# The first tile of gathered tokens taken before the expert choice is over, and eight weight units passed tile by tile

**Profiler page.** How to read it: one execution, slowest core, us unless ns; L and a number is a source line. 1 busy time by engine, 2 the same in 40 slices (tenths; PEclk the granted TensorE clock), 3 DMA queues, 4 the chain that set the end, 5 groups by cost and what they waited for, 6 DMA issues and landing times.

```text
span 1756.4 us, 43008 instructions
## 1 busy us (share of the span) xinstructions
PE 1695.1 (97%) x19754; PEld 1251.9 (71%) x19754; DVE 376.0 (21%) x695; ACT 185.4 (11%) x295; POOL 135.3 (8%) x204
## 2 busy tenths in 40 slices
PE   6998899979999999999999999999999999999997
PEld 3787567734477777778898989897878988434442
DVE  5431544532020211111111120202020202111113
ACT  4332432200000000000000000000000000000001
POOL 1000011030101010101010101000000000010000
PEclk9999959989999999999999999999999999999999
DMA  8620814699999999999999999999999999999995
GB/s 311 216 78 0 297 55 176 229 402 420 404 420 405 420 405 419 406 418 406 418 406 418 407 416 405 412 397 416 401 408 408 400 418 401 418 394 418 397 416 245
DMA packets 123341, 628.22 MB, mean 358 GB/s; under 512 B 11197, under 2 KB 14098, under 8 KB 106794
## 3 DMA queue, kind: packets, MB, share of 16 engines
q1 hardware_dynamic: 111872, 598.74, 84.3%
q0 software_dynamic: 10256, 23.91, 4.7%
q10 hardware_dynamic: 1050, 2.97, 0.4%
HBM read 609.37 MB, written 16.21 MB: 356 GB/s over the span
## 4 chain that ended last, share of the span: by engine, by line
PE 87%; DMA 8%; DVE 3%; ACT 1%; issue 1%; ACTq 0%; SPq 0%; DVEq 0%; POOLq 0%
PE bank L1780 47%; PE bank L1792 16%; PE bank L1794 8%; DMA ring<-in_w_e_up 5%; PE bank L1369 3%; PE bank L1370 3%; PE bank L1371 3%; DMA ring<-in_w_e_down 1%; PE bank L1621 1%; PE bank L1396 1%; PE bank L1617 1%; PE bank L1679 0%; DMA raw<-in_w_out 0%; PE bank L1391 0%; DMA pos_col<-in_pos 0%
## 5 line engine op out<-in xcount | busy, mean ns | idle before, releaser
L1780 PE MATMUL bank<-ring,xe 128*32 128x352 f32 x12288 | 918.8, 460 | 5.1 <-DVE xe L1293 3.0
L1780 PEld LDWEIGHTS bank<-ring,xe 128*32 128x32 f32 x12288 | 702.8, 110 | 215.1 <-issue 107.9
L1792 PE MATMUL bank<-ring,hidT 128*32 128x512 f32 x2816 | 410.8, 592 | 0.2
L1794 PEld LDWEIGHTS bank<-ring,hidT 128*32 128x32 f32 x2816 | 176.2, 110 | 125.3 <-issue 86.6
L1794 PE MATMUL bank<-ring,hidT 128*32 128x256 f32 x2816 | 262.8, 379 | 0.0
L1300 DVE TENSOR_TENSOR hid<-sg,bank 128x1056 f32<-128x1056 f32 x32 | 40.1, 1254 | 829.5 <-PE bank L1780 829.5
L1792 PEld LDWEIGHTS bank<-ring,hidT 128*32 128x32 f32 x2816 | 155.3, 110 | 21.2 <-issue 1.6
L881 ACT ACT_TABLE_LOAD x16 | 20.5, 1283 | 868.1 <-PE bank L1780 868.1
L643 POOL DMA_INDIRECT acc_dram<-yab,idx_s x15 | 24.3, 1622 | 1029.6 <-DVE yc L1311 1029.6
L1309 DVE SCALAR_TENSOR_TENSOR yab<-bank,gate_cur,gfab 128x512 f32<-128x512 f32 x16 | 12.0, 751 | 331.0 <-PE bank L1794 331.0
L881 ACT ACTIVATE sg<-bank 128x1056 f32<-128x1056 f32 x32 | 33.6, 1050 | 420.5 <-PE bank L1780 420.4
(11 more groups left out here) (262 smaller groups left out, 811.2 us busy)
## 6 DMA issues: line engine op xcount, KB each, us to landing
ring<-in_w_e_gate SPq DMA_DIRECT2D x128, 1408.0 KB, 25.8
ring<-in_w_e_up SPq DMA_DIRECT2D x128, 1408.0 KB, 24.7
ring<-in_w_e_down SPq DMA_DIRECT2D x96, 1536.0 KB
ring<-in_w_e_down SPq DMA_DIRECT2D x32, 1024.0 KB
raw<-in_w_ada SPq DMA_DIRECT2D x16, 1024.0 KB, 7.2
raw<-in_w_in SPq DMA_DIRECT2D x8, 1024.0 KB, 5.7
ada_f<-in_w_ada SPq DMA_DIRECT2D x4, 1024.0 KB, 16.3
raw<-in_w_out SPq DMA_DIRECT2D x4, 1024.0 KB, 8.3
```

Of the source, the lines that this page charges most:

```text
L1780: last = nc.tensor.matmul(bank[b][32 * g:32 * g + 32, 0:GCOLS], xe[:, t, c, :], w[:, n, GCOLS * g:GCOLS * g + GCOLS], start=c == 0, stop=c ...
L1792: nc.tensor.matmul(bank[6][r:r + 32, :], hidT[:, ph, t, c, :], w[:, n, 512 * h:512 * h + 512], start=first, stop=stop)
L1794: last = nc.tensor.matmul(bank[7][32 * g:32 * g + 32, 0:256], hidT[:, ph, 2, c, :], w[:, n, 256 * g:256 * g + 256], start=first, stop=stop)
```

**Starting point.**

| what | value |
|---|---|
| measured time, median of 3 runs | 1758.19 us (1757.03 to 1759.83) |
| profiled execution | 1758.52 us, its span 1756.4 us |
| TensorE matmul busy, whole span | 97% |
| chain that ended last | PE 87%, DMA 8%, DVE 3% |
| DMA busy share and rate, 400 to 450 us | 1.02, 418 GB/s |
| the same, 1390 to 1474 us | 1.02, 408 GB/s |
| first expert's first matmul | starts at 367.30 us |
| VectorE, fourth round of the choice | from 344.68 us; its fifth from 346.94 us |
| write of the last normed tile to DRAM (512 KB) | issued at 346.24 us; such writes land after 7.8 us (median) |
| latent part of the choice | ends at 356.3 us |
| DMA rate, 356 to 360 us | 424 GB/s |

**Task.**

```python
def ec_moe(h, lp):
    xf = h.reshape(n, D)                       # per request group: n = 512 latent or 128 context tokens
    probs = jax.nn.softmax((xf @ lp["w_router"]).astype(jnp.float32), axis=-1)
    cap = CAPACITY_FACTOR * n // N_EXPERTS     # 64 of 512, 16 of 128
    gate_vals, tok_idx = lax.top_k(probs.T, cap)
    xe = jnp.take(xf, tok_idx, axis=0)
    hid = jax.nn.silu(jnp.einsum("ecd,edf->ecf", xe, lp["w_e_gate"])) * jnp.einsum("ecd,edf->ecf", xe, lp["w_e_up"])
    ye = jnp.einsum("ecf,efd->ecd", hid, lp["w_e_down"]) * gate_vals[..., None].astype(h.dtype)
    y = jnp.zeros_like(xf).at[tok_idx.reshape(-1)].add(ye.reshape(-1, D))
    return y.reshape(B, L, D)

def trunk_layer(x, cond, lp, s0_f, s0_b, seg_len):
    ...
    h = rmsnorm(x, lp["norm_mix_g"]) * (1 + scale_a) + shift_a
    y, s_f, s_b = token_mixer(h, lp, s0_f, s0_b, seg_len)
    x = x + gate_a * y
    h = rmsnorm(x, lp["norm_ffn_g"]) * (1 + scale_f) + shift_f
    x = x + gate_f * ec_moe(h, lp)
    return x, s_f, s_b
```

**Patch.** The index table of the first tile of slots is made after round four of the choice, copied after round five, and the first tile is turned and scaled by VectorE after round seven, ahead of round eight. The second and third tile follow with an index table of their own each. On TensorE both blocks of `gate_rows` stand ahead of the context tile's transposes, the remaining index tables are turned between the units of the first tile's pass, and the first expert goes tile by tile through eight units (gate and up of the first half) in place of four. A unit still counts as used with its third tile. The wait of GpSimd for the last write of normed tokens (`xn2_out`) stays ahead of the gathers.

```diff
@@ -603,12 +603,10 @@
                     in_offset=bass.IndirectOffsetOnAxis(ap=idx, axis=0)).then_inc(xg_in[t], 16)
 
             pool.wait_ge(grow_ps, 2)
-            pool.wait_ge(idx_sb, 1)
-            gather(0, idxG[:, 0:1])
-            gather(1, idxG[:, 1:2])
-            pool.wait_ge(idx_sb, 2)
-            gather(2, idxG[:, 2:3])
-            pool.wait_ge(idx_sb, 4)
+            for t in range(ROW_TILES):
+                pool.wait_ge(idx_sb, t + 1)
+                gather(t, idxG[:, t:t + 1])
+            pool.wait_ge(idx_sb, 5)
             nc.gpsimd.memset(ycw[:, :], 0.0).then_inc(padded, 1)
             step(nc.gpsimd.tensor_copy(idx_f[:, :], idxS[:, 2 * EXPERTS - 2:2 * EXPERTS]))
             for h in range(2):
@@ -1229,7 +1227,41 @@
...
+            def rows_tile(i, t):
+
+                dve.wait_ge(xg_in[t], 16 * i + 16)
...
+            def tile_rows_of(t):
+
+                step(nc.vector.tensor_copy(gif[:, TOK * t:TOK * t + TOK], gi[:, TOK * t:TOK * t + TOK]))
+                slot_rows(quarters(rowsG[:, t, :]), gif[:, TOK * t:TOK * t + TOK], TOK, 4, 4.0, ALU.add).then_inc(topk, 1)
+
+            def tile_index(t):
+                dve.wait_ge(idx_ps, t + 1)
+                nc.vector.tensor_copy(idxG[:, :].rearrange("p (e t) -> p e t", t=3)[:, :, t], bank[(4, 5, 1)[t]][:, 0:EXPERTS]).then_inc(idx_sb, 1)
+
             for r in range(CAP_LAT // 8):
                 best(0, 8 * r, r == CAP_LAT // 8 - 1)
...
+                if r == 3:
+                    dve.wait_ge(q_set, 4 + TOK - CAP_CTX)
+                    tile_rows_of(0)
+                if r == 4:
+                    tile_index(0)
+                if r == 6:
+                    rows_tile(0, 0)
+            tile_rows_of(1)
             dve.wait_ge(r_prT, 2)
             step(nc.vector.tensor_copy(prT_c[:, :], bank[7][0:EXPERTS, P:2 * P]))
             best(L_LAT, CAP_LAT, False)
...
+            tile_index(1)
             best(L_LAT, CAP_LAT + 8, True)
...
+            tile_index(2)
+            dve.wait_ge(idx_ps, 4)
...
-            rows_in(0, True)
+            rows_tile(0, 1)
+            rows_tile(0, 2)
...
+            for b in range(2):
+                for kh in range(2):
+                    gate_rows(b, kh)
+            turn_row(T_LAT)
+            logits(T_LAT)
+            turn_rows(0, 1)
...
                     for t in range(ROW_TILES):
                         pe.wait_ge(xe_done, t + 1)
-                        for j in range(4):
+                        for j in range(8):
                             if t == 0:
+                                if j == 2:
+                                    turn_probs()
+                                if j == 4:
+                                    pe.wait_ge(grow_sb, 2)
+                                    pe.wait_ge(hid_done, 1)
+                                if j == 4:
+                                    turn_rows(1, 2)
+                                if j == 7:
+                                    turn_rows(2, 4)
                                 loaded(j, i)
+                            if t == 1 and j == 4:
+                                pe.wait_ge(idx_sb, 5)
                             last = into(j, t)
                             if t == ROW_TILES - 1:
                                 last.then_inc(unit_used, 1)
-                    pe.wait_ge(idx_sb, 4)
+                        if t == 0:
+                            turn_results()
                 for j, (kind, ph, q) in enumerate(BODY):
-                    if first and j < 4:
+                    if first and j < 8:
                         continue
```

More of the change, by code:

```diff
@@ L1231, in _, with slot_rows, quarters, rows_in @@
             dve.wait_ge(mod_in, 16)
+            dve.sem_inc(hid_done, 1)
+            dve.sem_inc(hT_done, 3)
             step(nc.vector.tensor_copy(prT_l[:, :], bank[6][0:EXPERTS, :]))
+            def slot_rows(out, slots, n, q, scalar, add):
+                return nc.vector.scalar_tensor_tensor(out=out, in0=slots.unsqueeze(1).broadcast_to([EXPERTS, q, n]), scalar=scalar,
+                                                      in1=qtab[:, 0:q].unsqueeze(2).broadcast_to([EXPERTS, q, n]), op0=ALU.mult, op1=add)
+            def quarters(table):
+                return table.rearrange("e (q s) -> e q s", q=4)
+            def rows_tile(i, t):
+                dve.wait_ge(xg_in[t], 16 * i + 16)
+                nc.vector.transpose(xe[:, t], xg[:, t, :].rearrange("p (r c) -> p c r", c=CH)).then_inc(xe_t, 1)
+                st = LAT if t < 2 else CTX
+                dve.wait_ge(xe_t, 3 * i + t + 1)
+                nc.vector.tensor_tensor(xe[:, t], xe[:, t], mtab[:, 2 + st, :].unsqueeze(2).broadcast_to([P, CH, TOK]), ALU.mult).then_inc(xe_m, 1)
+                dve.wait_ge(xe_m, 3 * i + t + 1)
+                nc.vector.tensor_tensor(xe[:, t], xe[:, t], mtab[:, st, :].unsqueeze(2).broadcast_to([P, CH, TOK]), ALU.add).then_inc(xe_done, 1)
+            def rows_in(i):
+                dve.wait_ge(unit_used, unit(15, i) - EXP_UNITS + 1)
+                for t in range(ROW_TILES):
+                    rows_tile(i, t)
+            def tile_rows_of(t):
[4 more added lines that the diff above has]
+                nc.vector.tensor_copy(idxG[:, :].rearrange("p (e t) -> p e t", t=3)[:, :, t], bank[(4, 5, 1)[t]][:, 0:EXPERTS]).then_inc(idx_sb, 1)
             for r in range(CAP_LAT // 8):
@@ L1258, in _ @@
             best(L_LAT, CAP_LAT, False)
-            dve.wait_ge(idx_ps, 1)
-            nc.vector.tensor_copy(idxG[:, :].rearrange("p (e t) -> p e t", t=3)[:, :, 0:2], bank[4][:, 0:2 * EXPERTS].rearrange("p (t e) -> p e t", t=2)).then_inc(idx_sb, 1)
+            tile_index(1)
             best(L_LAT, CAP_LAT + 8, True)
@@ L1271, in _ @@
             nc.vector.memset(quarters(rowsW[:, 1, :])[:, :, CAP_CTX:TOK], 0.0).then_inc(topk, 1)
[L1272 to L1275, removed]
+            tile_index(2)
+            dve.wait_ge(idx_ps, 4)
+            tables = bank[2][:, 0:4 * EXPERTS].rearrange("p (a t e) -> p a e t", a=2, t=2)
             nc.vector.tensor_copy(idxS[:, :].rearrange("p (e t) -> p e t", t=2), tables[:, 0]).then_inc(idx_sb, 1)
             nc.vector.tensor_copy(gateW[:, :].rearrange("p (e t) -> p e t", t=2), tables[:, 1]).then_inc(idx_sb, 1)
[L1278 to L1293, removed]
+            dve.wait_ge(idx_sb, 5)
             def activated(ph, i):
@@ L1324, in expert @@
                 if not last:
-                    rows_in(i + 1, False)
+                    rows_in(i + 1)
                 weigh(i, last)
-            rows_in(0, True)
+            rows_tile(0, 1)
+            rows_tile(0, 2)
             dve.wait_ge(gate_bias, 96)
@@ L1734, in _ @@
             mixed(T_LAT, 1, 1, every)
[L1736 to L1743, removed]
             def turn_table(out, table):
                 return nc.tensor.transpose(out, table, ident[0:EXPERTS, 0:EXPERTS])
-            pe.wait_ge(topk, 2)
@@ L1748, in _ @@
[L1748 to L1767, removed]
@@ L1768, in _, with turn_rows, turn_probs, turn_results @@
-            last.then_inc(gate_ps, 1)
+            def turn_rows(t, done):
+                pe.wait_ge(topk, done)
+                turn_table(bank[(4, 5, 1)[t]][:, 0:EXPERTS], rowsG[:, t, :]).then_inc(idx_ps, 1)
+            def turn_probs():
+                pe.wait_ge(r_pr, TILES)
+                nc.tensor.transpose(bank[7][0:EXPERTS, P:2 * P], pr[:, T_LAT, :], ident).then_inc(r_prT, 1)
+            def turn_results():
+                pe.wait_ge(grow_sb, 2)
+                pe.wait_ge(parts_set, 1)
+                pe.wait_ge(topk, 10)
+                for a, table in enumerate((rowsS, rowsW)):
+                    for t in range(2):
+                        k = 2 * a + t
+                        last = turn_table(bank[2][:, k * EXPERTS:(k + 1) * EXPERTS], table[:, t, :])
+                last.then_inc(idx_ps, 1)
+                for h in range(2):
+                    last = nc.tensor.matmul(bank[6][64 * h:64 * h + 64, :], parts_of[:, LAT:LAT + 1].broadcast_to([P, 64]), gate_row[:, h, :], start=True, stop=True)
+                last.then_inc(gate_ps, 1)
+                for q in range(4):
+                    last = nc.tensor.matmul(bank[7][32 * q:32 * q + 32, 0:256], parts_of[:, CTX:CTX + 1].broadcast_to([P, 32]),
+                                            gate_row[:, q // 2, q % 2 * 256:q % 2 * 256 + 256], start=True, stop=True)
+                last.then_inc(gate_ps, 1)
```

**After the run.** The kernel now needs 0.6% more time.

| | before | after |
|---|---|---|
| median | 1758.19 us (5 runs, 1755.98 to 1759.83) | 1768.49 us (5 runs, 1764.04 to 1768.94) |
| profiled execution, its span | 1758.52 us, 1756.4 us | 1768.72 us, 1766.8 us |
| chain that ended last | PE 87%, DMA 8% | PE 77%, DMA 18% |

The change costs 10.3 us: the ratio is 1.006, with a 95% interval of 1.0048 to 1.0072 (8.4 to 12.7 us).

What follows compares the result with a forecast made beforehand. The prediction took the stream of expert weights through DMA to bound the kernel. 1758.2 us plus 7.7 for the later first release, less 1.5 for clock and overlapping waits, gave 1764.5 us, range 1760 to 1768.5.

Steps and rivals of the forecast that it cites:

- The bound: From 400 us on the expert weight stream sets the end; lost DMA time never returns, TensorE's 2 us gain worth nothing.
- The first tile: Ahead of the first expert: gather at about 354.5 us, tile ready at 362.3, 5 us sooner than before.
- The second tile: In the first pass: index table turned ahead of the fifth unit near 369.7 us, tile ready near 378.
- The release: First ring buffer given back after 17 passes in place of 9, at about 388.8 us.
- the size of DMA's idle time: At the full ring before the first release: 7.7 us more of idling, less 1.5 us, added to 1758.2 us.
- The 1.5 us off: Taken off the sum for a clock that may recover sooner and waits that overlap in the first expert.
- The delay of the release: First release 7.7 us later than before, at about 388.8 us against 381.06, all of it lost to DMA.
- The start of the gap: The ring still fills at about 381 us, and DMA is idle from then until the first release.
- The rival of the prediction: DMA catches up or the ring fills late enough; the end follows TensorE's 2 us: 1756 us, chance of faster 0.08.

Runs made afterwards that it cites:

- its two variants: Kernel before with eight units in place of four passed tile by tile: 1767.84 us; kernel before with two spare 1.08 MB copies within DRAM: 1761.24 us.

**Why the prediction was right in its mechanism and too low in its size.**

**The main cause.** The expert weights come through a ring of 12 buffers and DMA bounds the rest of the kernel, so the time in which the ring is full and DMA idle is added at the end. Passing eight units tile by tile lets TensorE release the first unit only after 17 passes in place of 9. The 13th load went at 389.44 us and not at 381.06, and DMA lacked 10.8 us of transfer in that gap where it had lacked 1.2: 9.6 of the 10.3 us lost. With the eight units put into the kernel before, and its gathers left as they were, it took 1767.84 us against 1757.84 us. Copies of 2.16 MB put into the gap cost the changed kernel nothing that can be seen (1767.33 us against 1768.49 us) and cost the kernel before 3.4 us.

**The bound.** The prediction took the stream of weights for what sets the end, and a gap in it for lost for good. This held: the stream ran at 410 GB/s on either side, and never caught up. TensorE was through the eight units 1.4 us sooner than before, where 2 us had been reckoned (VectorE's product over their results starts at 397.48 us and not at 398.92), and this brought nothing; it only waited for weights from 990 us on, in place of 1474 us. The two limits lay close together all the same. An expert takes TensorE 85.2 us where it doesn't wait (540.82 to 626.00 us in the kernel before). By an estimate from this, with 15 more experts from the second one's start on (455.5 us before, 454.1 after), TensorE alone would have been through them at about 1733 and 1732 us. Its last matmul on expert weights ended at 1738.2 and 1748.6. So the wait for weights made up only some 5 us in the kernel before, and some 17 us in the changed one.

**The first tile.** Said: gather at 354.5 us, tile ready at 362.3. Measured: 354.21 and 362.38. The choice had the indices ready at 352.8 us, but the write of the last normed tokens had to land first, as was reckoned.

**The second tile.** Said: its index table turned near 369.7 and the tile ready near 378. Measured: 369.27 and 378.13. Splitting the index table in three tied the later two gathers to TensorE's place in the first pass.

**The release.** Said: 388.8 us. Measured: 389.44 us; from the second tile's start at 378.18 on it came to 1.25 us for each of the nine passes in place of 1.19, with the reaction of SyncE in it.

**The step that failed: the size of DMA's idle time.** The prediction took the delay of the release, 7.7 us, for the idle time gained, and then took 1.5 us off for a clock that might recover sooner and for waits that overlap: 6.2 us more, given as 1764.5 us. Measured were 9.6 us more of idling and a kernel 10.3 us slower. The 4 us that were missing lie mainly in the first two of these terms.

- The 1.5 us off. Nothing of it came. The clock did come back sooner: the granted clock was 0.50 until 365.5 us and 1.00 from 366, about 3.4 us after the first matmul at 362.42. (The prediction took 5.4 us from the kernel before; there it was 0.50 until 373 us and 1.00 from 373.5, which is 5.8 us after 367.30.) But the second tile's index table was turned only 0.4 us sooner than said (369.27 in place of 369.7), and the way from that table to the tile took 8.86 us in place of 8.3. TensorE waited 1.58 us for the tile, which was ready no sooner than the sum had it ahead of the 1.5 us.
- The delay of the release. It was put at 7.7 us. Counted from each kernel's first ring load, at 340.05 and 339.47 us, it was 9.0 us (49.97 against 41.01), about 1.3 us more: some 0.8 us from the second tile (TensorE took it up 38.7 us after the first ring load; the 378 us of the sum are 38.0 us after that of the kernel before) and 0.5 us from nine passes of 1.25 us.
- The start of the gap. It was put at 381 us, the time of the old release. DMA's rate fell to 367 GB/s from 378 us on and to 31 GB/s from 380. The next expert's three gathers, 3 x 128 rows of 1 KB or about 1 us at 410 GB/s, had been issued from 375.25 us on, ahead of the ring running full; they now came from 387.37 us on. Eight units alone, where those gathers kept their place (377.14 us), ran dry some 41.6 us behind the first ring load, the changed kernel and the one with the early gather and four units some 40.5. But two of the three gathers (0.13 MB each) moved their data between 388 and 392 us, inside the gap, so that at most some 0.4 us of this is a loss. That the gathers explain the shift is argued from these times; no run moved them alone.
- The restart. DMA was back at about 400 GB/s from 392 us on, and lacked about 1.5 us of transfer after the issue at 389.44. Before, when the release came while the last transfers were still landing, it had lacked 1.2 us. So this added only some 0.3 us.

What is left, 0.7 us between the 9.6 of idling and the 10.3 of the medians, is within the scatter of the runs.

**The rival of the prediction,** that DMA had slack and the end would follow TensorE (1756 us), fell: TensorE was sooner, and the kernel took 1768.49 us.

**What the early gather does by itself.** With four units tile by tile and the early gather kept, the kernel took 1763.92 us against 1757.84 us. TensorE started 4.2 us sooner, counted from the first ring load, and the time still rose, since the second tile's gather waited for the first pass and DMA lacked 5.7 us. Expected had been 1761 to 1762 us, from a release 3 us later. Counted from the first ring load it came 3.5 us later, and the queue ran dry about 1 us sooner, as in the changed kernel: 4.5 us more of idling.

The Trainium skill, in the page DMA: Bandwidth & Descriptors, section Anatomy of one DMA — SWDGE (gpsimd) path, says that DMA engines don't wait on semaphores themselves, and that such a wait is held by the issuing sequencer ahead of the dispatch. The trace agrees: SyncE issued nothing from about 359.4 to 389.44 us, its 30.0 us of waiting for TensorE, and the ring's transfers ran out while it stood at that wait.

**What to carry to other kernels.**

Where a stream of loads bounds the kernel, look first at when the first buffer is given back, not at when the compute starts. Count the units of work between the start and the first release: an order that passes n units before it finishes any holds back all n buffers, and with a ring of 12 here the step from 4 to 8 cost 10 us, while TensorE stayed busy through the whole gap. And price a gap from the moment the queue runs dry until it is back at full rate, not from one release to the other.

**What the runs showed of the hardware.**

- A queue of loads that had run dry needed about 2.5 us from the next issue (389.44 us) to about 400 GB/s (392 us), and lacked about 1.5 us of transfer by then. When the next issue came just before the queue ran dry (381.06 us), 1.2 us were still lost.
- Two copies of 1.08 MB within DRAM took their share of DMA's time like other traffic: the count of transfer time (4.9 us) and the added span (4.4 us) agree, with DMA at 410 and 390 GB/s while they stood in the queue. So such a copy was no dearer than a load to SBUF.
- The granted clock returned to its upper level (2.4 GHz) by 366 us in the changed kernel, about 3.4 us after the first expert matmul at 362.42, and between 373 and 373.5 us in the one before, 5.8 us after its first at 367.30. TensorE had stood idle for 9.89 us ahead of the one start and 3.02 us ahead of the other.
- The first ring load, ahead of which the kernel before and its two variants have the same code, came at 337.97, 340.05 and 342.00 us in their single executions, a scatter about as large as many effects one would look for.
